# The last layer's down product with tokens on partitions, in a kernel of three fused blocks

## The chip, the core and the metric

The kernel runs on one core of one Trainium2 chip. A core has five engines that run their own instruction streams and meet at semaphores: TensorE (PE, matrix products, reading SBUF and writing PSUM), VectorE (DVE), ScalarE (ACT), GpSimd (POOL) and SyncE (SP, which issues the loads here). The metric is the device time of one launch in microseconds, the median of several runs.

## The reference

A sequence of 256 tokens with 1024 features goes through a first block (two kinds of attention, then an expert layer) and a second block of two layers with modulation. The change touches only the end of the second layer and the final norm. Cut to that, the reference computes

```python
for i in range(2):                       # layer 0: attention, layer 1: convolution
    mod_l = jnp.split((silu_c @ ada_w[i] + ada_b[i])[:, None, :], 6, axis=-1)
    ...
    x = x + mod_l[2] * y_l
    x = x + mod_l[5] * swiglu(modulate(rmsnorm(x, ffn_norm_g[i]), mod_l[3], mod_l[4]),
                              ffn_w1[i], ffn_w3[i], ffn_w2[i])
return rmsnorm(x, final_g)

def swiglu(h, w1, w3, w2):
    return (jax.nn.silu(h @ w1) * (h @ w3)) @ w2
```

`w1` and `w3` are 1024 x 2816, `w2` is 2816 x 1024; `mod_l[5]` is one row of 1024 factors. All data are float32.

## The kernel before

The activations lie with features on partitions: `x` is 128 x 8 x 256, eight chunks of 128 features by 256 tokens. Weights come from HBM as tiles of 128 x 1024 (512 KB) into a ring of four slots. SP issues the loads in the order of the list `TILES`; a slot is loaded again when its tile has been split.

**Splitting.** Products of full precision are made from parts: ScalarE copies a tile to its rounded high half `wh` (`split_high`, L562), then POOL or VectorE subtracts it from the tile to make the low half `wl` (`split_low`, L571). For the two up tiles of a step, `a` and `b`, POOL does it (for the first few, VectorE), for the down tile `d` VectorE. There are two buffers of each half, so a tile's high half can only be made when the tile two before has been used by PE. Activations have halves too: `hh`, `hl` (together `hb`) and, for the gated values, `fgh`, `fgl`. A product is high x high, plus low activation x high weight, plus high activation x low weight.

**The FFN.** Both layers run `ffn(layer)` on each engine, over 22 tiles `f` of 128 hidden features: three peeled steps, a loop of four times four, three more. In a step PE makes the up products `a` and `b` of `f` and the down product of `f - 1` (`step` in the PE stream). The first two steps (`raw_product`, L788) run on the activations before their norm is known and are rescaled later; the first of them also sums the squares of the norm (`sums=11` for layer 1, L799). Later up products are wide: `wide_product` sends high and low activations as one moving operand of 512 columns through each `wh` chunk (L898), then 256 columns through each `wl` chunk (L901). The down product (`down`, L1293, through `split_product`, L838) takes a 128 x 128 chunk of the weights as stationary operand for each of eight chunks of output features, three times, and moves 256 tokens: 24 matmuls. It sums over all `f` in four banks of PSUM, `acc`, two output chunks to a bank.

ScalarE's stream of the first step (L1833 to L1853) is written out by hand: silu, splits ahead of time (`ahead`), and the high halves of the activations in four pieces (`h_highs`). VectorE makes those pieces and their low halves in between (`normalise`).

**The end.** `last_down` makes the last tile chunk by chunk. As pairs of chunks finish, VectorE multiplies by the modulation column and adds to `x` (L2515), ScalarE squares (norm 12, L1413), PE sums the squares with a matrix of ones (L785), ScalarE takes the inverse root (L1445, L1455), VectorE scales by it and by the final gain (L1954), and SP stores four pieces, each for two chunks (L752).

**Two other places.** In the convolution stage PE issues `keep_busy` products (L915) while it waits. In the expert stage of the first block, PE already makes products with tokens on partitions (L1154): 128 x 128 of the activations stationary, 512 columns of the weights moving; there the sums are copied out of PSUM (L1737) and transposed back (L1176).

Of the kernel before, what the change touches and what calls it, by code (L numbers as in the profile page):

```python
# [38 lines left out]
P = 128  # L39
T = 256  # L40
# [116 lines left out]
def plan_groups():  # L157
    uq, ukv = ([(what, tb, hf) for hf in range(2) for tb in range(TB)] for what in ("uq", "ukv"))
    g = [("norm", 0), ("in", 6), ("lam",), ("in", 7), ("in", 8), ("norm", 1), ("in", 0), ("norm", 2)]
    g += uq + [("in", 1)] + ukv + [("in", 2), ("in", 3), ("in", 4), ("in", 5)]  # L160
    for i, new, one, two_, three, four in attention_rounds():
        if new is not None:
            g.append(("z", new))
        if one is not None:
            g.append(("t", one))
        if new is not None:
            g.append(("qkT", new))
        if three is not None:
# [27 lines left out]
    g.append(("norm", 12))  # L196
    return g
# [9 lines left out]
IN_BANK = (5, 6, 9)  # L207
NORM_CHUNKS = (8, 3, 2, 4, 4, 8, 8, 8, 8, 8, 8, 8, 8)

# [65 lines left out]
def bank_fills(name):  # L275
# [7 lines left out]
          ("pw1_b", 16), ("dw_w", PE_CONV[0] * CONV), ("dw_p", len(PE_CONV) * TAPG * 4), ("dw_b", 8), ("ln_g", 8), ("ln_b", 8), ("pw2_b", 8),  # L283
          ("final_g", 8), ("cc", 16), ("lambdas", 4), ("q_norm", 96), ("k_norm", 96), ("fw", 128)]
CONSTS = [("ident", 128), ("iota", 128), ("ntri", 128), ("nones", 128),
# [12 lines left out]
def build(nc, d):  # L298

    with ExitStack() as ctx:  # L300
# [156 lines left out]
        diag = a4["diag"].rearrange("p (c k n) -> p c k n", k=TAPG, n=P)  # L457
        rep = a4["rep"].rearrange("p (h b n) -> p h b n", h=2, b=4)
        csig = a4["sig"].rearrange("p (b t) -> p b t", b=2)

# [69 lines left out]
        silued = sem("silued")  # L530
        final = sem("final")
        o_done, o_moved = sem("o_done"), sem("o_moved")
        mo_done, mo_moved = sem("mo_done"), sem("mo_moved")
# [105 lines left out]

        X_ADDS = {"ffn0": 8, "pw2": 12, "ffn1": 20}  # L640
        block = ctx.enter_context(nc.Block())
# [3 lines left out]
        def _(sp):  # L645
# [64 lines left out]
            while n < len(TILES):  # L710
# [35 lines left out]
                else:  # L746
                    load(n)
                    n += 1

            for q in range(4):  # L750
                sp.wait_ge(final, q + 1)
                sp.dma_start(d["out"][:, 2 * q:2 * q + 2, :], h[:, 2 * q:2 * q + 2, :]).then_inc(out_stored, 16)  # L752
            sp.wait_ge(out_stored, 64)
# [3 lines left out]
        def _(pe):  # L757
# [30 lines left out]
            def raw_product(n, out, width, start=True, sums=None, turn=0):  # L788
# [6 lines left out]
                for k in range(KC):  # L795
                    if sums is not None and k % 2 == 0:
# [4 lines left out]
                        if k == KC - 2:  # L801
                            fills(last, ("norm", sums))
                        pe.wait_ge(raw_low, 4 * turn + k // 2 + 1)
                    w = wh[:, b, k * P:(k + 1) * P]
# [4 lines left out]
                for k in range(KC):  # L809
                    last = mm(out[:, 0:cols], wl[:, b, k * P:(k + 1) * P], raw_h[:, k, 0:cols], start=False, stop=True,  # L810
                              skip_group_check=True)
                last.then_inc(tile_used, 1)

            def w8(t):
# [466 lines left out]
            def ffn(layer):  # L1281
# [11 lines left out]
                def down(f, it):  # L1293
                    q = NF * layer + f
                    pe.wait_ge(fg_low, q + 1 if it is None else it * FF_UNROLL + (q + 1))
                    split_product(TILE_NO["d", layer, f],
                                  [(acc[c // 2][:, (c % 2) * T:(c % 2 + 1) * T], chunk(c), fgh[:, f % 2, :], fgl[:, f % 2, :])
                                   for c in range(KC)], range(0, KC, 2) if f == 0 else (), it=it, per=per)

                def last_down():  # L1300
# [19 lines left out]
                over_ff(pe, step)  # L1320
                last_down()
                g_at[0] += 2 * NF
# [54 lines left out]
            norm(10, KC)  # L1377
            keep_busy(9)
            fills(features(bank(("pw2", 0)), "pw2", 0, cv, ready=silued), ("pw2", 0))
# [3 lines left out]
            ffn(1)  # L1383
            norm(12, KC)
            assert g_at[0] == len(GROUPS)
# [3 lines left out]
        def _(act):  # L1389
# [431 lines left out]
            def ffn(layer):  # L1821
# [8 lines left out]
                def step(f, it=None):  # L1830
                    b = GROUP_NO["fa", layer, f] % NB
                    raw = f < 2 and it is None
                    if raw:  # L1833
# [13 lines left out]
                        if f == 0:  # L1847
# [89 lines left out]
            logs_ready()  # L1937
            norm(12, x[:, :, :], KC, [], prev=("norm", 11), piece_ready=added(X_ADDS["pw2"], 2))
            rootof(12)


        @block.vector
        def _(dve):
# [501 lines left out]
            def ffn(layer):  # L2445
# [61 lines left out]
                over_ff(dve, step)  # L2507
                if layer == 0:
                    shift_low(3, mod(1, 0))
                for f in range(KC):  # L2510
                    if f < KC - 2:
                        dve.wait_ge(pair_done, 3 * layer + f // 2 + 1)
# [5 lines left out]
                    if layer == 0 and f % 2 and f >= 3:  # L2518
                        dve.wait_ge(x_added, f - 1)
# [93 lines left out]
            ffn(1)  # L2613
            norm(12)
            dve.wait_ge(x_added, X_ADDS["ffn1"])
            for q in range(4):
                apply(x[:, 2 * q:2 * q + 2, :], h[:, 2 * q:2 * q + 2, :], par("final_g")[:, 2 * q:2 * q + 2], 2, final)

# [196 lines left out]
```

## Time and profile before

| what | us |
|---|---|
| median of 3 runs (lowest to highest) | 1694.67 (1693.54 to 1696.02) |
| the profiled execution's own time | 1695.31 |
| its span from first to last instruction | 1693.1 |
| mean granted clock of TensorE in it, share of full | 0.997 |
| TensorE busy | 1655.0 (98%) |
| VectorE busy | 1168.1 (69%) |
| ScalarE busy | 922.9 (55%) |
| GpSimd busy | 756.2 (45%) |

The profile is of one execution. Times in a time line count from the start of its span. Matmuls are pipelined, so the distance between the starts of two matmuls counts, not the duration shown for one. An entry in square brackets at a row's end is the idle time of that engine before the row, and the instruction that ended it.

### The profile page before, as it was taken

The numbers are of one execution on the slowest core, as the hardware profiler recorded it, in microseconds if no ns is written. First come the engines' busy times: TensorE is split into PE (matmuls) and PEld (weight loads), VectorE is DVE, ScalarE is ACT, GpSimd is POOL, SyncE is SP. The second block draws the span as 40 slices with busy tenths as digits, with TensorE's granted clock in tenths as the row PEclk, the third lists the DMA queues.
The fourth block names the chain that finished last, engine by engine and source line by source line (L and its number), as shares of the span: only waits on it lengthen the run. The fifth ranks groups of instructions, "written<-read, shape, count | busy, mean of one in ns | idle before, by whom it ended". The sixth has DMA issues, their size and how long they took to land.

```text
span 1693.1 us, 31046 instructions
## 1 busy us (share of the span) xinstructions
PE 1655.0 (98%) x10698; PEld 1467.9 (87%) x10698; DVE 1168.1 (69%) x2092; ACT 922.9 (55%) x1515; POOL 756.2 (45%) x357
## 2 busy tenths in 40 slices
PE   8999999999999999999999999999999999999998
PEld 8778999988999998888888879968899988789997
DVE  4772289777777777788777876365755579675555
ACT  4573455587666665545455464265555564555554
POOL 4500668888999991000000004403455744235553
PEclk9999999999999999999999999999999999999999
DMA  6303555587555547888888863303555543146553
GB/s 248 99 27 120 168 201 184 185 284 264 180 178 168 181 165 256 287 287 290 291 291 288 289 232 100 98 2 125 174 186 185 184 149 117 62 153 187 186 185 123
DMA packets 86343, 312.38 MB, mean 184 GB/s; under 512 B 9843, under 2 KB 9843, under 8 KB 86131
## 3 DMA queue, kind: packets, MB, share of 16 engines
q1 hardware_dynamic: 85972, 309.38, 54.5%
q0 software_dynamic: 288, 1.97, 0.3%
q8 instruction: 44, 0.72, 0.2%
q14 instruction: 39, 0.31, 0.1%
HBM read 310.26 MB, written 1.05 MB: 184 GB/s over the span
## 4 chain that ended last, share of the span: by engine, by line
PE 84%; DVE 7%; ACT 3%; issue 3%; POOL 1%; DMA 1%; DVEq 0%; SPq 0%; ACTq 0%; POOLq 0%
PE psr L898 17%; PE psr L838 15%; PE psr L1154 10%; PE acc_all L1154 10%; PE psr L901 9%; PE acc_all L838 7%; PE psr L1101 3%; PE psr L1046 2%; PE psr L785 1%; DVE arena L2561 1%; POOL wl L571 1%; DVE wl L571 1%; ACT wh L562 1%; PE psr L933 1%; PE psr L826 1%
## 5 line engine op out<-in xcount | busy, mean ns | idle before, releaser
L571 POOL TENSOR_TENSOR wl<-ring,wh 128x1024 fp32r<-128x1024 f32 x276 | 674.2, 2445 | 556.9 <-ACT wh L562 541.5
L562 ACT ACTIVATE wh<-ring 128x1024 fp32r<-128x1024 f32 x470 | 494.7, 1054 | 300.0 <-PE psr L838 150.5
L898 PE MATMUL psr<-hb,wh 128*128 128x512 f32 x1344 | 343.6, 397 | 0.7 <-DVE hb L1982 0.7
L571 DVE TENSOR_TENSOR wl<-ring,wh 128x1024 fp32r<-128x1024 f32 x194 | 240.4, 1239 | 61.2 <-ACT wh L562 60.1
L898 PEld LDWEIGHTS psr<-hb,wh 128*128 128x128 f32 x1344 | 240.8, 189 | 45.7 <-DVE hb L1982 2.3
L838 PE MATMUL psr<-hb,wh 128*128 128x256 f32 x1600 | 213.4, 286 | 6.4 <-DVE hb L1979 3.7
L838 PEld LDWEIGHTS psr<-hb,wh 128*128 128x128 f32 x1600 | 200.7, 192 | 10.5 <-DVE hb L1979 4.5
L901 PEld LDWEIGHTS psr<-hb,wl 128*128 128x128 f32 x1344 | 182.7, 190 | 15.9 <-DVE wl L571 1.7
L1154 PE MATMUL psr<-wh,hb 128*128 128x512 f32 x504 | 196.1, 389 | 0.0
L1154 PE MATMUL acc_all<-wh,hb 128*128 128x512 f32 x504 | 196.1, 389 | 0.0
L901 PE MATMUL psr<-hb,wl 128*128 128x256 f32 x1344 | 187.7, 282 | 1.0 <-DVE wl L571 0.8
L2655 POOL DMA_DIRECT2D arena<-in_consts x1 | 0.8, 754 | 361.1 <-DVE x L2359 361.1
L1711 ACT ACTIVATE hb<-arena 128x256 fp32r (+1 forms) x126 | 52.6, 418 | 167.9 <-PE acc_all L1154 167.9
L838 PE MATMUL psr<-hb,wl 128*128 128x256 f32 x800 | 113.0, 284 | 0.7 <-POOL wl L571 0.7
L1154 PEld LDWEIGHTS psr<-wh,hb 128*128 128x128 f32 x504 | 94.6, 188 | 19.7
L1154 PEld LDWEIGHTS acc_all<-wh,hb 128*128 128x128 f32 x504 | 94.6, 188 | 19.7
L2203 DVE SCALAR_TENSOR_TENSOR sq<-sq,acc_all 128x1024 f32<-128x1024 f32 x91 | 110.6, 1216 | 0.4
L838 PEld LDWEIGHTS psr<-hb,wl 128*128 128x128 f32 x800 | 103.4, 192 | 1.3 <-POOL wl L571 1.1
L1154 PE MATMUL psr<-wl,hb 128*128 128x512 f32 x252 | 98.0, 389 | 0.0
L1154 PE MATMUL acc_all<-wl,hb 128*128 128x512 f32 x252 | 98.0, 389 | 0.0
L2505 DVE TENSOR_TENSOR fgl<-arena,fgh 128x256 fp32r<-128x256 f32 x40 | 81.2, 2029 | 21.2 <-ACT fgh L1866 21.2
L2269 DVE TENSOR_TENSOR lanes<-psr,lanes 128x256 f32<-128x256 f32 x88 | 37.4, 425 | 73.5 <-ACT lanes L1667 73.4
(373 smaller groups left out, 2722.6 us busy)
## 6 DMA issues: line engine op xcount, KB each, us to landing
ring<-in_peer_u SPq DMA_DIRECT2D x128, 512.0 KB, 3.5
ring<-in_peer_v SPq DMA_DIRECT2D x128, 512.0 KB, 5.1
sq<-in_ada_w SPq DMA_DIRECT2D x91, 512.0 KB, 4.1
ring<-in_ffn_a SPq DMA_DIRECT2D x44, 512.0 KB, 4.0
ring<-in_ffn_b SPq DMA_DIRECT2D x44, 512.0 KB, 3.4
ring<-in_ffn_d SPq DMA_DIRECT2D x44, 512.0 KB, 3.5
ring<-in_pw SPq DMA_DIRECT2D x24, 512.0 KB, 3.6
ring<-in_w_in SPq DMA_DIRECT2D x18, 512.0 KB, 3.4
```

The source lines that it names most:

```text
L562: nc.scalar.activation(wh[:, q % 2, :], ring[:, s, :], ACT.Copy).then_inc(high_ready, 1)
L571: eng.tensor_tensor(wl[:, q % 2, :], ring[:, n % NS, :], wh[:, q % 2, :], ALU.subtract)\
L838: return mm(out, w, a, start=start, stop=stop, skip_group_check=True)
L898: mm(ps[:, :], wh[:, b, chunk(k)], hb[:, k, :, :], start=(k == 0), stop=False, skip_group_check=True)
L901: last = mm(ps[:, 0:T], wl[:, b, chunk(k)], hh[:, k, :], start=False, stop=(k == KC - 1), skip_group_check=True)
L1046: last = mm(ps[:, m * T:(m + 1) * T], w[:, k, m * P:(m + 1) * P], mixed[:, k0 + k, :], start=(k0 + m + k == 0), stop=(k0 + k == 7), skip_g ...
L1101: last = mm(psr[b][:, g * P:(g + 1) * P], oneA[:, i, g, :], oneB[i][:, g, :], start=True, stop=True)
L1154: last = mm(sums[2 * tb + half][:, :], act_part[:, tb * P:(tb + 1) * P], weights[:, w, half * 512:(half + 1) * 512], start=start, stop=sto ...
L1711: A(dst, part, ACT.Copy).then_inc(c_high, 1)
L2203: STT(out=w, in0=w, scalar=1.0, in1=c_rows[0], op0=ALU.mult, op1=ALU.mult, accum_out=ada[:, m, 0:1]).then_inc(ada_used, 1)
L2269: drains(TT(rights[c % 4], psr[GROUP_NO["uw", c] % NB][:, 0:T], rights[c % 4], ALU.add), ("uw", c))
L2505: TT(fgl[:, f % 2, :], fg[:, f % 2, :], fgh[:, f % 2, :], ALU.subtract).then_inc(fg_low, 1)
```

## The change

In layer 1 alone the down product puts tokens on partitions. For each of two blocks of 128 tokens and each of two halves of 512 output features, a 128 x 128 piece of the activations is the stationary operand and 512 columns of the weights move: 4 matmuls for each of the three parts, 12 for a tile. A bank of `acc` holds one block and one half.

What follows from the new layout:

- `x` is transposed by PE (`x_rows`, 16 transposes within the first product of layer 1's FFN) into `acc`; ScalarE copies the four banks out to `result` in its first step of the FFN, and the first down product waits for each bank's copy (`rows_moved`).
- The modulation factors are spread to a row over all partitions by 8 small products of PE in the place of `keep_busy(9)`, and ScalarE copies them to `gate_row` (128 x 1024) after the high halves for the second pointwise product.
- The final gain comes as a 512 KB array `final_row` of 128 equal rows, by one more load on SP's queue.
- After the last tile VectorE multiplies the sums by `gate_row` and adds `result`, per block and half; ScalarE squares with an accumulator over the row, and makes the inverse root of one column; VectorE scales by it and by `final_row`. Norm 12 on PE is gone. The stores are again four, of 128 x 512.

`gate_row`, `final_row` and `result` lie where the convolution's diagonals were. The core of the diff:

```diff
@@ SP
+                    if TILES[n - 1] == ("a", 1, 2):
+                        drained(sp, ("conv", PE_CONV[-1]))
+                        sp.dma_start(final_row, d["final_row"]).then_inc(row_loaded, 16)
...
             for q in range(4):
+                tb, part = q // 2, slice(q % 2 * 512, (q % 2 + 1) * 512)
                 sp.wait_ge(final, q + 1)
-                sp.dma_start(d["out"][:, 2 * q:2 * q + 2, :], h[:, 2 * q:2 * q + 2, :]).then_inc(out_stored, 16)
+                sp.dma_start(d["out"][tb * P:(tb + 1) * P, part], result[:, tb, part]).then_inc(out_stored, 16)
@@ PE, raw_product
                         if k == KC - 2:
                             fills(last, ("norm", sums))
+                        if sums == 11:
+                            x_rows(k)
+                            x_rows(k + 1)
                         pe.wait_ge(raw_low, 4 * turn + k // 2 + 1)
...
+            def x_rows(c):
+                pe.wait_ge(row_in, 1)
+                pe.wait_ge(x_added, X_ADDS["ffn0"] + c // 2 + 1)
+                for tb in range(TB):
+                    last = nc.tensor.transpose(acc[2 * tb + c // 4][:, c % 4 * P:(c % 4 + 1) * P],
+                                               x[:, c, tb * P:(tb + 1) * P], ident)
+                if c == KC - 1:
+                    last.then_inc(rows_made, 1)
@@ PE, down
+                    if layer == 1:
+                        token_product(f, it)
+                        return
...
+                def token_product(f, it):
+                    n = TILE_NO["d", 1, f]
+                    b = split_no(n) % 2
+                    def products(acts, weights, start=False, stop=False):
+                        for tb in range(TB):
+                            for half in range(2):
+                                if start:
+                                    pe.wait_ge(rows_moved, 2 * tb + half + 1)
+                                last = mm(acc[2 * tb + half][:, :], acts[:, f % 2, tb * P:(tb + 1) * P],
+                                          weights[:, b, half * 512:(half + 1) * 512], start=start, stop=stop,
+                                          skip_group_check=True)
+                        return last
+                    pe.wait_ge(high_ready, at(it, per, split_no, n) + 1)
+                    products(fgh, wh, start=(f == 0))
+                    products(fgl, wh)
+                    low_ready(pe, n, it, per)
+                    products(fgh, wl, stop=True).then_inc(tile_used, 1)
+                def last_token_product():
...
+                    for tb in range(TB):
+                        for acts, weights in ((fgh, wh), (fgl, wh), (fgh, wl)):
+                            for half in range(2):
+                                last = mm(...)
+                        last.then_inc(block_done, 1)
@@ PE, before the second pointwise product, and the end
-            keep_busy(9)
+            pe.wait_ge(rep_moved, 4 * len(PE_CONV))
+            for c in range(KC):
+                last = mm(acc[c // 4][:, c % 4 * P:(c % 4 + 1) * P], ada[:, 48 + 40 + c, 0:1].broadcast_to([P, P]), ident,
+                          start=True, stop=True)
+            last.then_inc(row_spread, 1)
...
             ffn(1)
-            norm(12, KC)
@@ ACT, ffn step 0, after the fourth h_highs
+                        if f == 0 and layer == 1:
+                            act.wait_ge(rows_made, 1)
+                            drained(act, ("conv", PE_CONV[-1]))
+                            for n in range(4):
+                                A(result[:, n // 2, n % 2 * 512:(n % 2 + 1) * 512], acc[n][:, :], ACT.Copy)\
+                                    .then_inc(rows_moved, 1)
@@ ACT, after mixed_high(cv, q), and the end
+            act.wait_ge(row_spread, 1)
+            A(gate_row, acc_all[:, 0:D], ACT.Copy).then_inc(row_in, 1)
...
-            norm(12, x[:, :, :], KC, [], prev=("norm", 11), piece_ready=added(X_ADDS["pw2"], 2))
-            rootof(12)
+            for tb in range(TB):
+                for half in range(2):
+                    part = slice(half * 512, (half + 1) * 512)
+                    act.wait_ge(block_sums, 2 * tb + half + 1)
+                    st.do(A(sq[:, half * 512:(half + 1) * 512], result[:, tb, part], ACT.Square,
+                            accum_out=small[:, 16 + 2 * half:17 + 2 * half]))
+                st.do(A(small[:, 17:18], small[:, 16:17], ACT.Identity, bias=small[:, 18:19]))
+                st.do(A(small[:, 17:18], small[:, 17:18], ACT.Ln, scale=1.0 / D, bias=eps))
+                A(small[:, 20 + tb:21 + tb], small[:, 17:18], ACT.Exp, scale=-0.5).then_inc(token_root, 1)
@@ DVE, the end
+            def block(tb):
+                dve.wait_ge(block_done, tb + 1)
...
+                for half in range(2):
+                    TT(acc[2 * tb + half][:, :], acc[2 * tb + half][:, :], gate_row[:, parts[half]], ALU.mult)\
+                        .then_inc(dve_step, 1)
...
+                for half in range(2):
+                    dve.wait_ge(dve_step, n0 + half + 1)
+                    TT(result[:, tb, parts[half]], acc[2 * tb + half][:, :], result[:, tb, parts[half]], ALU.add)\
+                        .then_inc(block_sums, 1)
+            def rows(tb):
+                dve.wait_ge(token_root, tb + 1)
+                dve.wait_ge(row_loaded, 16)
+                dve.wait_ge(block_sums, 2 * tb + 2)
+                for half in range(2):
+                    part = slice(half * 512, (half + 1) * 512)
+                    STT(out=result[:, tb, part], in0=result[:, tb, part], scalar=small[:, 20 + tb:21 + tb],
+                        in1=final_row[:, part], op0=ALU.mult, op1=ALU.mult).then_inc(final, 1)
+            block(0)
+            block(1)
+            rows(0)
+            rows(1)
```

## Rows read from the trace of the kernel before

**Rows 1.** The page, part 4: shares of the chain that ended last.

```profile
PE 84%; DVE 7%; ACT 3%; issue 3%; POOL 1%; DMA 1%; DVEq 0%; SPq 0%; ACTq 0%; POOLq 0%
```

**Rows 2.** Timeline, one step of layer 1's loop: start, us, engine, line, work.

```profile
1633.99 0.28 PE L838 MATMUL acc_all<-fgh,wh 128*128 128x256 f32 x1
...
1635.60 2.41 POOL L571 TENSOR_TENSOR wl<-ring,wh 128x1024 fp32r<-128x1024 f32 x1 [3.38 <-ACT wh L562]
...
1636.88 2.00 PE L898 MATMUL psr<-hb,wh 128*128 128x512 f32 x8
...
1638.72 1.11 PE L901 MATMUL psr<-hb,wl 128*128 128x256 f32 x8
...
1642.46 0.28 PE L838 MATMUL acc_all<-fgh,wh 128*128 128x256 f32 x1
```

**Rows 3.** Timeline, expert stage, one tile of products with tokens on partitions.

```profile
900.14 0.39 PE L1154 MATMUL psr<-wh,hb 128*128 128x512 f32 x1
...
902.86 0.39 PE L1154 MATMUL psr<-wh,hb 128*128 128x512 f32 x1
```

**Rows 4.** Chain of waits, first product of layer 1's FFN: start, us, what.

```profile
1489.92 1.10 PE psr L799 x4
...
1498.38 0.97 PE psr L810 x8
```

**Rows 5.** Timeline, start of layer 1's FFN, first down product.

```profile
1504.91 0.28 PE L838 MATMUL acc_all<-fgh,wh 128*128 128x256 f32 x1
...
1507.78 1.86 PE L898 MATMUL psr<-hb,wh 128*128 128x512 f32 x6
...
1508.90 1.04 ACT L562 ACTIVATE wh<-ring 128x1024 fp32r<-128x1024 f32 x1
...
1515.40 0.36 PE L838 MATMUL acc_all<-fgh,wh 128*128 128x256 f32 x1 [0.29 <-ACT wh L562]
```

**Rows 6.** Timeline, end of the expert stage: bank copies and transposes.

```profile
992.88 0.60 ACT L1737 ACTIVATE arena<-psr 128x512 f32<-128x512 f32 x1 [4.13 <-PE acc_all L1154]
...
993.38 0.59 ACT L1737 ACTIVATE arena<-acc_all 128x512 f32<-128x512 f32 x1
...
993.76 1.94 PE L1176 MATMUL psr<-cst,arena 128*128 128x128 f32 x16 [0.97 <-DVE arena L2354]
```

**Rows 7.** Timeline of PE in two other stages, with idle time before.

```profile
17.88 0.74 PE L838 MATMUL psr<-hb,wh 128*128 128x256 f32 x4 [2.24 <-DVE hb L1979]
...
1147.06 1.96 PE L1269 MATMUL psr<-arena,ones 128*128 128x512 f32 x4 [1.71 <-DVE arena L2421]
```

**Rows 8.** Windows: stretch, us, busy by engine, granted clock (third last), DMA.

```profile
18.00:20.00 2.00, 2.00 (x13) 2.00 (x14) 2.00 (x2) 0.00 (x0) 2.00 (x1) 0.68 0.75 264
20.00:22.00 2.00, 2.00 (x11) 2.00 (x11) 1.79 (x8) 1.06 (x1) 0.87 (x2) 0.50 0.33 84
...
1146.00:1148.00 2.00, 0.94 (x3) 0.49 (x4) 1.78 (x3) 2.00 (x4) 0.79 (x1) 1.00 0.00 0
```

**Rows 9.** Timeline around the last convolution and the second pointwise product.

```profile
1457.36 1.28 DVE L2585 SCALAR_TENSOR_TENSOR arena<-psr,arena 128x512 f32<-128x512 f32 x2
...
1470.52 0.22 ACT L1402 ACTIVATE raw_h<-ada 128x8 fp32r<-128x8 f32 x1
...
1473.33 0.63 ACT L1413 ACTIVATE sq<-x 128x512 f32<-128x512 f32 x1 [2.60 <-DVE x L2605]
```

**Rows 10.** Timeline, the kernel's end.

```profile
1679.67 0.38 PE L1308 MATMUL acc_all<-fgh,wh 128*128 128x256 f32 x1 [0.31 <-DVE fgl L2505]
...
1687.26 3.25 DVE L1954 SCALAR_TENSOR_TENSOR sq<-x,prm,lanes 128x256 f32<-128x256 f32 x8 [3.34 <-ACT lanes L1455]
1688.16 2.71 SPq L752 DMA_DIRECT2D out<-sq  x4
```

**Rows 11.** Line L1800 by form: ns min/median/max, first and last start.

```profile
L1800 ACT ACTIVATE arena<-psr,stat x24: 677/686/692, 1107.6 to 1138.7; 128x512 f32<-128x512 f32 x24
L1800 ACT ACTIVATION_READ_ACCUMULATOR arena<-psr,stat x24: 192/198/213, 1108.2 to 1139.3; 128x1 f32 x24
```

More of the change, by code:

```diff
@@ L195, in plan_groups @@
     g += [(x, 1, f) for f in range(NF) for x in ("fa", "fb")]
-    g.append(("norm", 12))
     return g
@@ L207 @@
 IN_BANK = (5, 6, 9)
-NORM_CHUNKS = (8, 3, 2, 4, 4, 8, 8, 8, 8, 8, 8, 8, 8)
+NORM_CHUNKS = (8, 3, 2, 4, 4, 8, 8, 8, 8, 8, 8, 8)
 def squares_before(k):
@@ L283 @@
           ("pw1_b", 16), ("dw_w", PE_CONV[0] * CONV), ("dw_p", len(PE_CONV) * TAPG * 4), ("dw_b", 8), ("ln_g", 8), ("ln_b", 8), ("pw2_b", 8),
-          ("final_g", 8), ("cc", 16), ("lambdas", 4), ("q_norm", 96), ("k_norm", 96), ("fw", 128)]
+          ("cc", 16), ("lambdas", 4), ("q_norm", 96), ("k_norm", 96), ("fw", 128)]
 CONSTS = [("ident", 128), ("iota", 128), ("ntri", 128), ("nones", 128),
@@ L458, in build @@
         rep = a4["rep"].rearrange("p (h b n) -> p h b n", h=2, b=4)
+        gate_row, final_row = (a4["diag"][:, n * D:(n + 1) * D] for n in range(2))
+        result = a4["diag"][:, 2 * D:4 * D].rearrange("p (b n) -> p b n", b=TB)
         csig = a4["sig"].rearrange("p (b t) -> p b t", b=2)
@@ L531, in build @@
         final = sem("final")
+        row_spread, row_in, row_loaded = sem("row_spread"), sem("row_in"), sem("row_loaded")
+        rows_made, rows_moved, block_done = sem("rows_made"), sem("rows_moved"), sem("block_done")
+        block_sums = sem("block_sums")
+        token_root = sem("token_root")
         o_done, o_moved = sem("o_done"), sem("o_moved")
@@ L638, in over_ff @@
                 step(f)
-        X_ADDS = {"ffn0": 8, "pw2": 12, "ffn1": 20}
+        X_ADDS = {"ffn0": 8, "pw2": 12}
         block = ctx.enter_context(nc.Block())
@@ L1298, in down @@
                                    for c in range(KC)], range(0, KC, 2) if f == 0 else (), it=it, per=per)
+                def token_product(f, it):
[16 more added lines that the diff above has]
+                def last_token_product():
+                    n = TILE_NO["d", 1, NF - 1]
+                    b, f = split_no(n) % 2, (NF - 1) % 2
+                    pe.wait_ge(fg_low, NF * (layer + 1))
+                    pe.wait_ge(high_ready, split_no(n) + 1)
+                    low_ready(pe, n)
+                    for tb in range(TB):
+                        for acts, weights in ((fgh, wh), (fgl, wh), (fgh, wl)):
+                            for half in range(2):
+                                last = mm(acc[2 * tb + half][:, :], acts[:, f, tb * P:(tb + 1) * P],
+                                          weights[:, b, half * 512:(half + 1) * 512], start=False, stop=(weights is wl),
+                                          skip_group_check=True)
+                        last.then_inc(block_done, 1)
                 def last_down():
@@ L1320, in ffn @@
                 over_ff(pe, step)
-                last_down()
+                if layer == 0:
+                    last_down()
+                else:
+                    last_token_product()
                 g_at[0] += 2 * NF
@@ L2507, in ffn @@
                 over_ff(dve, step)
-                if layer == 0:
-                    shift_low(3, mod(1, 0))
+                if layer == 1:
+                    return
+                shift_low(3, mod(1, 0))
                 for f in range(KC):
                     if f < KC - 2:
-                        dve.wait_ge(pair_done, 3 * layer + f // 2 + 1)
+                        dve.wait_ge(pair_done, f // 2 + 1)
                     else:
@@ L2517, in ffn @@
                         .then_inc(x_added, 1)
-                    if layer == 0 and f % 2 and f >= 3:
+                    if f % 2 and f >= 3:
                         dve.wait_ge(x_added, f - 1)
@@ L2613, in _ @@
             ffn(1)
[L2614 to L2617, printed above, removed]
+            dve.wait_ge(row_in, 1)
+            dve.wait_ge(rows_moved, 4)
+            def block(tb):
+                dve.wait_ge(block_done, tb + 1)
+                parts = [slice(half * 512, (half + 1) * 512) for half in range(2)]
+                n0 = st.n
+                for half in range(2):
+                    TT(acc[2 * tb + half][:, :], acc[2 * tb + half][:, :], gate_row[:, parts[half]], ALU.mult)\
+                        .then_inc(dve_step, 1)
+                    st.n += 1
+                for half in range(2):
[14 more added lines that the diff above has]
+            rows(1)
         @block.gpsimd
@@ L2775 @@
         "dw_b": _columns(a["od_dw_b_2"]), "ln_g": _columns(a["od_ln_g_2"]), "ln_b": _columns(a["od_ln_b_2"]),
-        "pw2_b": _columns(a["od_pw2_b_2"]), "final_g": _columns(a["final_g_2"]),
+        "pw2_b": _columns(a["od_pw2_b_2"]),
         "cc": np.stack([a["c_2"][0], a["c_ctx_2"]], 1).reshape(KC, P, 2).transpose(1, 0, 2).reshape(P, 16),
@@ L2789 @@
         "consts": c1, "consts2": c2, "chunks": chunks,
+        "final_row": np.ascontiguousarray(np.broadcast_to(a["final_g_2"], (P, D))),
         "params": np.ascontiguousarray(np.concatenate([params[n] for n, _ in PARAMS], 1)),
@@ L2810 @@
          for n, v in arrays.items()}
-    d["out"] = nc.dram_tensor("out_0", (P, KC, T), F32, kind="ExternalOutput").ap()
+    d["out"] = nc.dram_tensor("out_0", (T, D), F32, kind="ExternalOutput").ap()
     build(nc, d)
     r = _run(nc, [{f"in_{n}": v for n, v in arrays.items()}], core_ids=[0])
-    return np.ascontiguousarray(r.results[0]["out_0"].transpose(2, 1, 0).reshape(1, T, D))
+    return np.ascontiguousarray(r.results[0]["out_0"].reshape(1, T, D))
```

## Prediction

> **What bounds the kernel now.** I read the shares of the chain that ended last first, then the time line of the layer that the change touches, step by step. The chain is TensorE (PE) for 84% [rows 1]: the kernel goes as fast as PE issues, and other engines count only where PE waits for them. One step of layer 1's FFN lasts 1642.46 - 1633.99 = 8.47 us [rows 2]. Of it the down product takes 1636.88 - 1633.99 = 2.89 us (24 matmuls of 256 columns, 0.120 us apart) and the two up products the other 5.58; PE has no wait in it. So there are three places to price: the steps, where PE's pitch decides; the start of this FFN, where work is added; and the end, where PE, VectorE (DVE) and ScalarE (ACT) take turns. The sum is made against the profiled execution (span 1693.1 us, 1695.31 with what lies around it) and its difference is put on the median, 1694.67.
>
> **The steps: a gain of 3.2 us.** The new down product has 12 matmuls of 512 columns in place of 24 of 256, with the activations as stationary operand. The expert stage already issues exactly this form: 12 matmuls, half of a 1024-wide row each, with waits between the groups. One tile of it takes 902.86 - 900.14 = 2.72 us, 0.227 us a matmul [rows 3]. So a step gains 2.89 - 2.72 = 0.17 us. It counts for down products 1 to 19, between the first undisturbed one and the last up product: 19 x 0.17 = 3.2 us. Product 20 runs while VectorE prepares product 21, whose start hangs on the last up product, so its 0.17 us is lost; product 0 and product 21 are priced below. What could take the gain is the splitting of weights behind it: GpSimd (POOL) ends a low half at 1638.01 and PE uses it at 1638.72 [rows 2]; with 0.17 us less that leaves 0.5 us, so no new wait. If that cover were gone, all 3.2 us would be lost.
>
> The Trainium skill's page "TensorE: Matmul & The Clock Gate", section "Back-to-back issue gap", speaks against the gain: it gives a warm matmul 262 cycles at 256 columns and 518 at 512. From that page's figures my estimate is 2.62 us for 24 and 2.59 us for 12, a gain of 0.03 us a step and 0.6 us in all instead of 3.2. The two rows above, 0.120 and 0.227 us, disagree with it: here the fixed part of a matmul is larger.
>
> **The residual's transposes: 1.8 us on the path.** 16 transposes of 128x128 go into the first product of layer 1's FFN, ahead of each wait for a low half. From 1489.92 to 1499.35 the chain is PE without a break [rows 4], so nothing hides them; VectorE and ScalarE continue from the end of the product that follows and slip as well. The expert stage's 16 transposes of the same form last 1.94 us, the last one some 0.27 of it: a pitch of 0.11 us, 16 x 0.11 = 1.8 us [rows 6]. Bounds: 0.9 if some fall into waits, 3.6 if each takes two passes.
>
> **The first down product: 3.3 us of new wait.** This is the costly place. Times here are those of before, without the 1.8 us. Before, down product 0 starts at 1504.91 and the wide up products follow from 1507.78, slowly, because VectorE still makes the low halves of the activations; down product 1 starts at 1515.40 [rows 5]. Now product 0 may only start a bank when ScalarE has copied the transposed residual out of it, and ScalarE comes to the copies after the last high half, where at 1508.90 it began a split [rows 5]. Copies of 128x512 start 0.50 us apart and last 0.60 [rows 6]: banks are free at 1509.50, 1510.00, 1510.50 and 1511.00. PE therefore stands still for some 4.6 us, starts the fourth matmul at 1511.05, and after nine pitches of 0.227 us comes to the wide products at 1513.09. Their halves are all ready by then, so they run at full speed: 5.58 us, and down product 1 starts at 1518.67. That is 1518.67 - 1515.40 = 3.3 us late. Queued behind the copies on ScalarE are the next high half (its buffer is free only after product 0, 1513.25, so it does not wait for the copies themselves), the second silu, the gate and the split for down product 1; I get 1518.1 for that split, still ahead of PE. Bounds: 2.3 if the copies are quicker or come a piece earlier, 4.3 if that ScalarE chain ends 1 us after PE asks for it.
>
> **The clock: 1.0 us.** PE stood still for 2.24 us before 17.88 [rows 7], and the granted clock then fell from 1.00 to 0.68 and 0.50 (half is the lower level, 1.2 GHz) over 18 to 22 us: (0.32 + 0.50) x 2 / 0.5 = 3.3 us at half clock [rows 8]. After 1.71 us, at 1147.06, it stayed at 1.00 [rows 7, 8]. A stand of 4.6 us should make it fall. 3.3 us at half clock cost 1.65 us of PE work if all of it is needed, nothing if it lies in the stand itself or over the first four matmuls, which follow the copies anyway. I take 1.0 of 0 to 1.65.
>
> **What I cost at nothing.** The modulation row: 8 small products replace 9 filler products while PE waits for the silu. ScalarE's copy of 128x1024 (near a split of that size, 1.04 us [rows 5]) lies in the 2.60 us in which ScalarE waits for VectorE before the first square of the residual [rows 9]. VectorE in turn waits for a small ScalarE operation, at 1470.52, that now stands behind the copy [rows 9]; if that cover is gone it costs up to 1.04, so bounds 0 to 1.04. The final gain's row, 512 KB more on SP's queue, goes out behind the third up tile's load and ahead of loads that are still waiting for their slot; bounds 0 to 0.3. POOL's queue gets nothing new.
>
> **The end: 1.15 us less.** Before, the last tile starts at 1679.67 and the last scaled piece is made at 1690.51, 10.84 us later; the store takes the remaining 2.59 to the end of the span [rows 10]. Now, from the tile's start: six products, 5 x 0.227 + 0.39, and a handover, 1.57. VectorE then does four 128x512 operations per block, two in 1.28 us [rows 9], so 0.60 apart: block 0's sums at 3.45 and 4.05, block 1's at 5.85 and 6.45. ScalarE squares each half: the accumulator is read 0.6 us after the start and takes 0.20 [rows 11], with a handover 0.84; three one-column steps of 0.22 [rows 9] and a handover make 0.78. Block 1's root is there at 6.8 + 0.84 + 0.78 = 8.4, the two scalings end at 9.7. The stores are of the same size. 10.84 - 9.7 = 1.15 us. Bounds: 0 if each step hands over more slowly, 2 if the squares overlap.
>
> **Sum.** -3.2 + 1.8 + 3.3 + 1.0 - 1.15 = +1.75 us. Forecast 1694.67 + 1.75 = 1696.4 us: no change that can be told, since a difference under 0.2% (3.4 us) is about what a measurement of this kernel can't tell from none.
>
> **Rivals.**
> - *The steps don't get shorter*, because the splits on POOL and VectorE come late and PE waits out what it saves, 8.47 us as before: for it, that only 0.5 us is left at POOL; against it, PE's unbroken steps. It loses 3.2: 1699.6, slower. Chance 0.10.
> - *The clock stays low* for two such stretches, because PE resumes in steps of 0.50 us: 3.3 in place of 1.0, 1698.7, slower. For it, rows 8's fall; against it, that the fall there ended under steady work. Chance 0.10.
> - *512 columns cost twice 256*, so the change does nothing to the steps: 12 x 2 x 0.120 = 2.88 us as before, 0 in place of -3.2, 1699.6, slower. Against it stand the expert stage's rows [rows 3]. The Trainium skill's page named above comes near this case. Chance 0.04.
> - *Faster*: two matmuls in a row have the same stationary operand here, and the product goes at the pace of a load, 0.19 us instead of 0.227: 12 x 0.19 = 2.28, 0.61 a step, 11.6 us in all, 1688.0. It decides from a pitch of about 0.205 on, where the steps' gain passes 8.3 us. Against it: the expert stage loads its operand twice in the same way and keeps 0.227 [rows 3]. Chance 0.06.
> - *My forecast*, 0.70. The bounds of the transposes (-0.9, +1.8), the first product (-1, +1), the clock (-1, +0.65) and the end (-0.85, +1.15), taken as independent (root of the sum of squares, 1.9 and 2.5), give it a range of its own of 1694.5 to 1698.9. About 0.08 of the 0.70 lies over 0.2% slower, 0.01 over 0.2% faster.
>
> Together: slower 0.10 + 0.10 + 0.04 + 0.08 = 0.32, faster 0.06 + 0.01 = 0.07, same the remaining 0.61. The range 1692.7 to 1700.0 takes all bounds at their low end at once (-3.75) below, and above the slower rivals with a little on top; the fast rival is left out.
>
> **What the changed kernel's profile would show.** Down products of layer 1 at 12 matmuls and 2.72 us, steps of 8.30 us; 16 transposes adding 1.8 us to the first product; PE waiting some 4 to 5 us for ScalarE's copies before the first down product, and a granted clock under 1.00 just after; the last scaling 9.7 us after the last tile's start. I am wrong if PE does not wait there, if a step lasts under 8.2 us or 8.47 us, or if down product 1 starts less than 3 or more than 8 us later than before.

## The result, and the profile after

The changed kernel takes 1697.04 us (median of 15 runs, 1696.14 to 1699.88); the kernel before took 1695.1 us in the 15 runs beside them (1693.35 to 1697.49). The ratio is 1.0017, with a 95% interval of 1.0010 to 1.0023: 1.9 us slower, inside the 0.2% that the prediction called no change. The profiled execution took 1696.76 us, its span is 1694.6 us, TensorE's mean granted clock 0.995.

The page after, part 4, the shares of the chain that ended last:

```profile
PE 84%; DVE 7%; ACT 4%; issue 3%; POOL 1%; DVEq 1%; DMA 0%; SPq 0%; ACTq 0%; POOLq 0%
```

The bound is what it was [rows 1]. So nearly everything can be read from PE's time line, in the three places that were priced.

**One step of the loop.** The time line after; columns as in [rows 2].

```profile
1637.33 1.09 PE L1334 MATMUL acc_all<-wh,fgh 128*128 128x512 f32 x4
...
1638.95 2.40 POOL L576 TENSOR_TENSOR wl<-ring,wh 128x1024 fp32r<-128x1024 f32 x1 [3.35 <-ACT wh L567]
...
1640.08 1.98 PE L920 MATMUL psr<-hb,wh 128*128 128x512 f32 x8
...
1641.89 1.12 PE L923 MATMUL psr<-hb,wl 128*128 128x256 f32 x8
...
1645.64 0.63 PE L1334 MATMUL acc_all<-wh,fgh 128*128 128x512 f32 x2
```

The down product takes 1640.08 - 1637.33 = 2.75 us for 12 matmuls (2.89 for 24 before), the step 1645.64 - 1637.33 = 8.31 us (8.47 before [rows 2]). No PE row has an idle time before it. POOL ends a low half at 1638.95 + 2.40 = 1641.35, 0.54 us ahead of PE's use of it at 1641.89.

**The start of layer 1's FFN.** The chain of waits first (start, us, what), then PE's and ScalarE's time lines and the windows (stretch, us, busy by engine, granted clock third last, DMA), all of the changed kernel:

```profile
1488.96 1.10 PE psr L808 x4
1490.06 0.44 PE acc_all L831 x4
...
1491.84 0.44 PE acc_all L831 x4
...
1493.62 0.44 PE acc_all L831 x4
...
1495.40 0.44 PE acc_all L831 x4
```

```profile
1504.73 1.12 PE L822 MATMUL psr<-raw_h,wl 128*128 128x258 f32 x8
1510.41 2.17 PE L1334 MATMUL acc_all<-wh,fgh 128*128 128x512 f32 x4 [4.56 <-ACT arena L1922]
1512.38 1.91 PE L1334 MATMUL acc_all<-wh,fgl 128*128 128x512 f32 x4
1514.08 1.15 PE L1334 MATMUL acc_all<-wl,fgh 128*128 128x512 f32 x4
1515.07 1.99 PE L920 MATMUL psr<-hb,wh 128*128 128x512 f32 x8
...
1519.69 1.11 PE L923 MATMUL psr<-hb,wl 128*128 128x256 f32 x8
1520.96 1.16 PE L1334 MATMUL acc_all<-wh,fgh 128*128 128x512 f32 x4 [0.16 <-ACT wh L567]
```

```profile
1506.16 0.91 ACT L1543 ACTIVATE hb<-sq,ada 128x256 fp32r<-128x256 f32 x2 [1.50 <-DVE sq L2047]
...
1508.88 0.91 ACT L1543 ACTIVATE hb<-sq,ada 128x256 fp32r<-128x256 f32 x2 [0.86 <-DVE sq L2047]
1509.69 2.04 ACT L1922 ACTIVATE arena<-acc_all 128x512 f32<-128x512 f32 x4
```

```profile
1508.00:1510.00 2.00, 0.00 (x0) 0.00 (x0) 1.82 (x6) 1.14 (x4) 0.00 (x0) 1.00 0.67 248
1510.00:1512.00 2.00, 1.59 (x4) 0.98 (x5) 1.97 (x5) 1.73 (x4) 0.00 (x0) 0.70 0.04 14
1512.00:1514.00 2.00, 2.00 (x6) 1.60 (x6) 0.86 (x3) 0.00 (x0) 0.00 (x0) 0.50 0.53 156
1514.00:1516.00 2.00, 2.00 (x10) 1.57 (x9) 0.00 (x0) 0.67 (x1) 0.00 (x0) 0.95 0.26 107
```

The transposes (L831) stand in the chain four times with 0.44 us, 1.76 in all. PE then stands still for 4.56 us, and what it waits for is ScalarE's copies (L1922), which come after the last high half (L1543). The granted clock falls to 0.70 and 0.50 as PE resumes. Down product 1 starts 1520.96 - 1488.96 = 32.00 us after the first product of this FFN; before it was 1515.40 - 1489.92 = 25.48 [rows 4, 5]. So this place lost 6.52 us.

**The end.** The time line after:

```profile
1682.21 0.72 PE L1354 MATMUL acc_all<-wh,fgh 128*128 128x512 f32 x2 [0.44 <-DVE fgl L2585]
...
1690.47 0.20 ACT L2019 ACTIVATE small<-small 128x1 f32<-128x1 f32 x1
1690.71 1.41 DVE L2717 SCALAR_TENSOR_TENSOR arena<-arena,small 128x512 f32<-128x512 f32 x2 [0.51 <-ACT small L2019]
```

The last scaling ends at 1690.71 + 1.41 = 1692.12, 9.91 us after the last tile's start, where it was 10.84 [rows 10]; the store takes 2.48 us more in place of 2.59.

**The account.** From the first product of this FFN to the end of the span it was 1693.1 - 1489.92 = 203.18 us and is 1694.6 - 1488.96 = 205.64: 2.46 us more. That is +6.52 at the start, -3.02 in the steps (down products 1 to 20 start 157.91 us apart, 160.93 before), and -1.04 at the end (0.93 and 0.11). The first product itself comes 0.96 us earlier; it lay between 1488.8 and 1491.8 in the eight profiled executions of this study, with no order that follows the kernels. That spread comes from stages that the change does not touch. The sums of squares that PE makes ahead of the second pointwise product, and of all that was added, show it (before, then after):

```profile
1457.72 3.69 PE L785 MATMUL psr<-sq,ones 128*128 128x256 f32 x16 [0.26 <-ACT sq L1413]
```

```profile
1456.84 3.69 PE L794 MATMUL psr<-sq,ones 128*128 128x256 f32 x16 [0.26 <-ACT sq L1478]
```

From there to the first product of this FFN it was 1489.92 - 1457.72 = 32.20 us and is 1488.96 - 1456.84 = 32.12 (32.12 to 32.25 in all eight executions). So distances are compared from that product on.

### The profile page after: what moved, and what is told of

Read it like the earlier page. It is cut to its first block, busy times and chain, and to the rows that moved or that the text cites. A ratio compares the mean times of both kernels' runs of the same rounds, so it can differ in the third digit from the quotient of the medians.

```text
span 1694.6 us, 30534 instructions
## 1 busy us (share of the span) xinstructions
PE 1651.5 (97%) x10432; PEld 1453.6 (86%) x10432; DVE 1168.6 (69%) x2088; ACT 927.4 (55%) x1528; POOL 755.6 (45%) x357
## 4 chain that ended last, share of the span: by engine, by line
PE 84%; DVE 7%; ACT 4%; issue 3%; POOL 1%; DVEq 1%; DMA 0%; SPq 0%; ACTq 0%; POOLq 0%
PE psr L920 17%; PE psr L860 15%; PE psr L1176 10%; PE acc_all L1176 10%; PE psr L923 9%; PE acc_all L860 4%; PE psr L1123 3%; PE acc_all L1334 3%; PE psr L1068 2%; DVE arena L2642 1%; POOL wl L576 1%; ACT wh L567 1%; PE psr L794 1%; DVE wl L576 1%; PE psr L955 1%
## 5 line engine op out<-in xcount | busy, mean ns | idle before, releaser
L567 ACT ACTIVATE wh<-ring 128x1024 fp32r<-128x1024 f32 x470 | 494.9, 1054 | 301.2 <-PE psr L860 149.8
```

The lines of the kernel that those rows point to most:

```text
L567: nc.scalar.activation(wh[:, q % 2, :], ring[:, s, :], ACT.Copy).then_inc(high_ready, 1)
```

## The experiments

All are edits of the changed kernel. The runs of the kernel before beside them gave 1695.22 us (27 runs; for transposes late and no residual 1694.99, 21 runs). The table is from the traces, in us: how long after the first product of this FFN down products 0 and 1 start, what it is from down product 1 to the end of the span, and the sum against the 203.18 of before; then the change of the measured median.

| kernel | product 0 | product 1 | 1 to end | trace | median |
|---|---|---|---|---|---|
| before | 14.99 | 25.48 | 177.70 | | |
| changed | 21.45 | 32.00 | 173.64 | +2.46 | +1.9 |
| copies early | 16.73 | 27.24 | 173.64 | -2.30 | -3.0 |
| transposes late | 19.68 | 30.33 | 173.55 | +0.70 | +1.0 |
| both moved | 16.71 | 25.48 | 173.64 | -4.06 | -5.3 |
| wait filled | 21.46 | 30.93 | 173.56 | +1.31 | +0.9 |
| no residual | 14.96 | 25.47 | 173.60 | -4.11 | -3.0 |
| 256 columns | 21.45 | 32.77 | 176.66 | +6.25 | +5.8 |

**Copies early.** ScalarE makes the four copies before the third high half, in place of after the fourth.

```diff
+                            if layer == 1:
+                                act.wait_ge(rows_made, 1)
...
+                                    A(result[...], acc[n][:, :], ACT.Copy).then_inc(rows_moved, 1)
                             h_highs(turn, shift, (2,))
...
-                        if f == 0 and layer == 1:
-                            act.wait_ge(rows_made, 1)
...
```

> ScalarE's four copies of the transposed residual move ahead of the third piece of high halves, right behind the split for the first down product; nothing else is changed. The changed kernel stood at +1.9 us to the kernel before. Theory (the first down product waits for copies that come too late): ScalarE is idle for 1.5 us at that place, so TensorE waits under 0.6 us before down product 0 instead of 4.7, the granted clock stays at 1.00, and down product 1 starts some 4.7 us earlier: -2.7 us to the kernel before. Rival (the 2.0 us of copies have to be paid by ScalarE's chain wherever they stand): 2.0 us of the 4.8 stay, -0.9 us to the kernel before.

Measured: 1692.17 us (11 runs), ratio 0.9983 (0.9974 to 0.9992). ScalarE's and PE's time lines of this kernel:

```profile
1504.92 2.04 ACT L1919 ACTIVATE arena<-acc_all 128x512 f32<-128x512 f32 x4
1506.84 0.92 ACT L1543 ACTIVATE hb<-sq,ada 128x256 fp32r<-128x256 f32 x2
```

```profile
1506.05 1.46 PE L1334 MATMUL acc_all<-wh,fgh 128*128 128x512 f32 x4
...
1516.56 1.16 PE L1334 MATMUL acc_all<-wh,fgh 128*128 128x512 f32 x4 [0.30 <-ACT wh L567]
```

The copies now take the 1.50 us that ScalarE spent waiting for VectorE ahead of the third high half. They last 2.04 us, so that half starts 0.32 us later, counted from the first product (1506.84 - 1489.32 = 17.52, 1506.16 - 1488.96 = 17.20 in the changed kernel); ScalarE's next wait for VectorE, 0.86 us there, takes that up. PE's stand is gone, the granted clock is 1.00 in every window from 1500 to 1518 us, and down product 1 comes 4.76 us earlier (32.00 to 27.24). What is left over the kernel before is 27.24 - 25.48 = 1.76 us: the transposes, and nothing for the copies.

**Both moved.** The same, and the 16 transposes go from the first up product to between `a` and `b` of step 1.

```diff
-                        if sums == 11:
-                            x_rows(k)
-                            x_rows(k + 1)
...
                     up("a", f, it, ...)
+                    if layer == 1 and f == 1 and it is None:
+                        for c in range(KC):
+                            x_rows(c)
                     up("b", f, it)
```

> The copies as in the run before, and the 16 transposes move from the first product of the FFN to between its third and fourth (a and b of f = 1). Theory (in the first product nothing hides them, since VectorE and ScalarE go on from the end of the second; later TensorE has some 1.6 us of waits for VectorE's low halves that they can fill): another 1.5 us less than with the copies alone, -4.2 us to the kernel before. Rival (TensorE's work has to be paid wherever it stands): the same as with the copies alone, -2.7 us.

Measured: 1689.87 us (8 runs), ratio 0.9971 (0.9960 to 0.9982), the fastest kernel here by its median; the interval overlaps those of copies early and no residual. PE's time line of it:

```profile
1501.39 1.91 PE L828 MATMUL acc_all<-cst,x 128*128 128x128 f32 x16
...
1505.99 1.09 PE L1331 MATMUL acc_all<-wh,fgh 128*128 128x512 f32 x4
...
1514.76 1.17 PE L1331 MATMUL acc_all<-wh,fgh 128*128 128x512 f32 x4 [0.27 <-ACT wh L567]
```

Product 0 is still 1.72 us later than before, product 1 is not later at all: 8.77 us lie between them, 10.49 before, where PE waited in that stretch for VectorE's and ScalarE's pieces. The transposes now take that time.

**Transposes late.** The transposes' edit alone; the copies stay after the fourth high half.

```diff
-                        if sums == 11:
-                            x_rows(k)
-                            x_rows(k + 1)
...
+                    if layer == 1 and f == 1 and it is None:
+                        for c in range(KC):
+                            x_rows(c)
                     up("b", f, it)
```

> The 16 transposes alone are moved, from before the first up products of the layer's FFN to between a and b of its second expert step; ScalarE's four copies stay where the changed kernel has them, behind the split. Theory (two prices that add: 1.74 us of TensorE for the transposes, and about 4.8 us for the copies' lateness at the first down product, clock included): the transposes now run ahead of the late point, so the first down product still starts when the copies end, 15.0 + 4.7 us or so after the first product of the FFN less the 1.74 that the chain on ScalarE does not win; ScalarE's chain starts 1.74 earlier, so the whole moves up by 1.74 less what the transposes now push in front of b1: first product to second down product about 30.3 to 32.0, time 0 to 1.7 under the changed kernel, 1695.3 to 1697.0. Rival (the transposes are the trigger of the wait, by the late start of ScalarE's chain): with them moved the first down product starts within 1 us of the before kernel's offset of 14.99 from the first product, the clock stays at 1.00, and the time is near that with both moved, 1690.

Measured: 1696.03 us (11 runs), ratio 1.0000 (0.9991 to 1.0009). PE's time line and the windows:

```profile
1509.70 2.16 PE L1331 MATMUL acc_all<-wh,fgh 128*128 128x512 f32 x4 [2.81 <-ACT arena L1922]
...
1520.35 1.15 PE L1331 MATMUL acc_all<-wh,fgh 128*128 128x512 f32 x4 [0.17 <-ACT wh L567]
```

```profile
1510.00:1512.00 2.00, 2.00 (x5) 1.30 (x5) 1.93 (x5) 1.02 (x3) 0.00 (x0) 0.57 0.00 0
1512.00:1514.00 2.00, 2.00 (x7) 1.52 (x6) 0.18 (x1) 0.00 (x0) 0.00 (x0) 0.58 0.86 238
```

The rival, that the early transposes cause the wait, falls. Product 1 comes 1.67 us earlier than in the changed kernel, which is the price of the transposes, and the rest of the loss, 30.33 - 25.48 = 4.85 us, stays. The two prices add: 1.76 or 1.67 for the transposes, 4.76 or 4.85 for the late copies, whichever is taken first. A stand of 2.81 us, too, was enough for the clock to fall.

**Wait filled.** 18 products of ones by ones, into a bank that is free, ahead of down product 0's wait (the trace counts two matmuls for each, 36).

```diff
+                    if f == 0:
...
+                        for _ in range(18):
+                            mm(psr[b2][:, 0:P], ones, ones, start=True, stop=True)
                     pe.wait_ge(high_ready, at(it, per, split_no, n) + 1)
```

> Nothing is moved; TensorE fills its 4.7 us of waiting before down product 0 with 18 small products into a free bank. Theory (the fall of the clock after the wait costs 1.1 us in down product 0, which takes 4.7 us, and some more in what ScalarE does after it): the granted clock stays at 1.00, down product 0 takes 3.5 us, and the kernel stands at +0.6 us to the kernel before. Rival (down product 0 is paced by the copies and the clock costs nothing): +1.9 us as the changed kernel.

Measured: 1696.09 us (11 runs), ratio 1.0003 (0.9994 to 1.0012). PE's time line and two of the windows:

```profile
1505.55 4.18 PE L1343 MATMUL psr<-ones 128*128 128x128 f32 x36
1510.27 1.88 PE L1334 MATMUL acc_all<-wh,fgh 128*128 128x512 f32 x4 [0.54 <-ACT arena L1927]
...
1513.85 1.99 PE L920 MATMUL psr<-hb,wh 128*128 128x512 f32 x8
```

```profile
1510.00:1512.00 2.00, 1.73 (x5) 0.87 (x6) 1.97 (x5) 1.59 (x4) 0.00 (x0) 1.00 0.00 0
1512.00:1514.00 2.00, 2.00 (x10) 1.64 (x9) 0.71 (x3) 0.00 (x0) 0.00 (x0) 1.00 0.60 174
```

The products take what the wait would have taken (21.46 us to product 0, as in the changed kernel), and the granted clock is 1.00 in every window from 1500 to 1518 us. Product 0 takes 1513.85 - 1510.27 = 3.58 us in place of 1515.07 - 1510.41 = 4.66. So the clock's part of the loss is 1.08 us by the trace; the medians differ by 0.95, which their intervals alone would not tell from nothing.

**256 columns.** The new layout, but 24 matmuls of 256 columns.

```diff
-                            for half in range(2):
+                            for quarter in range(4):
+                                half, part = quarter // 2, quarter % 2
...
```

> Down products 0 to 20 of the layer move 256 columns of the weights at a time, 24 matmuls in place of 12; layout, operands and all else as in the changed kernel. Theory (the gain of a step comes from the width, since 24 x 0.120 = 2.88 us against 12 x 0.227 = 2.72): steps of 8.47 us again instead of 8.31, 3.1 us more than the changed kernel, +5.0 us to the kernel before. Rival (the gain comes from the layout, whatever the width): steps of 8.31 us, +1.9 us.

Measured: 1700.99 us (8 runs), ratio 1.0032 (1.0021 to 1.0042). PE's time line:

```profile
1515.19 1.91 PE L1335 MATMUL acc_all<-wh,fgl 128*128 128x256 f32 x8
1516.89 1.91 PE L1335 MATMUL acc_all<-wl,fgh 128*128 128x256 f32 x8
1518.60 2.14 PE L920 MATMUL psr<-hb,wh 128*128 128x512 f32 x8
...
1533.08 1.12 PE L1335 MATMUL acc_all<-wh,fgh 128*128 128x256 f32 x8
...
1535.96 2.00 PE L920 MATMUL psr<-hb,wh 128*128 128x512 f32 x8
...
1541.55 1.12 PE L1335 MATMUL acc_all<-wh,fgh 128*128 128x256 f32 x8
```

The step is 8.47 us again, the down product 2.88. From product 1 to the end it is 176.66 us, 1.04 less than before: the whole gain of the steps is gone and exactly the gain of the end is left. The width of the matmul is what shortens the steps, not the layout. In its profiled execution the clock also stayed low for longer at the start. The windows:

```profile
1512.00:1514.00 2.00, 0.78 (x3) 0.81 (x4) 1.81 (x5) 2.00 (x6) 0.00 (x0) 0.51 0.39 156
1514.00:1516.00 2.00, 2.00 (x10) 2.00 (x10) 1.63 (x5) 0.54 (x2) 0.00 (x0) 0.50 0.11 27
1516.00:1518.00 2.00, 2.00 (x12) 2.00 (x11) 0.00 (x0) 0.00 (x0) 0.00 (x0) 0.50 0.65 236
1518.00:1520.00 2.00, 2.00 (x10) 1.79 (x10) 0.00 (x0) 1.10 (x2) 0.00 (x0) 0.79 0.00 0
```

Product 1 comes 0.77 us later than in the changed kernel, of which the narrower matmuls of product 0 explain 24 x 0.120 - 12 x 0.229 = 0.13 at most. So some 0.6 us of the 6.25 in the table goes with the clock of that one execution and not with the width.

**No residual.** No transposes, no copies, no waits for them; the last addition takes the modulation row, so the output lacks the residual.

```diff
-                        if sums == 11:
-                            x_rows(k)
-                            x_rows(k + 1)
...
-                                    pe.wait_ge(rows_moved, 2 * tb + half + 1)
+                                    pe.wait_ge(row_in, 1)
...
-                                A(result[:, n // 2, n % 2 * 512:(n % 2 + 1) * 512], acc[n][:, :], ACT.Copy)\
-                                    .then_inc(rows_moved, 1)
...
-                    TT(result[:, tb, parts[half]], acc[2 * tb + half][:, :], result[:, tb, parts[half]], ALU.add)\
+                    TT(result[:, tb, parts[half]], acc[2 * tb + half][:, :], gate_row[:, parts[half]], ALU.add)\
...
```

> The residual is left out of the output: no transposes to rows, no copies of them by ScalarE, no waits for them, and the last addition takes the modulation row instead (the same operation at the same size). The rest is as in the changed kernel. Theory (the residual's way to token rows costs 6.5 us in the changed kernel, and nothing more than a fraction of a us once both parts are moved): first product to second down product 25.5 us as before and as with both moved, time 1689 to 1690.5, within 1 us of the kernel with both moved (1689.87). Rival (the moved version still pays for the 16 transposes, 1.9 us of TensorE in the stage): 1.5 to 2 us below it, 1688.

Measured: 1692.03 us (11 runs), ratio 0.9982 (0.9973 to 0.9991). PE's time line:

```profile
1505.39 1.09 PE L1331 MATMUL acc_all<-wh,fgh 128*128 128x512 f32 x4
...
1515.90 1.16 PE L1331 MATMUL acc_all<-wh,fgh 128*128 128x512 f32 x4 [0.29 <-ACT wh L567]
```

By the trace it is the kernel with both moved: 25.47 and 25.48 us to product 1, 173.60 and 173.64 from there. So once both are moved, the residual's way to token rows costs nothing that the trace shows. The medians don't repeat this: 1692.03 lies above the 1689 to 1690.5 that was expected and 2.2 us over 1689.87, with intervals that overlap. The profiled executions put 1.15 us of such a difference ahead of the first product (it starts at 1490.43 here and at 1489.28 there). What the rest is stays open.

## Why the prediction was right

| term | predicted | measured | from |
|---|---|---|---|
| steps | -3.2 | -3.02 | time lines; 256 columns takes it away |
| transposes | +1.8 | +1.76, +1.67 | chain; copies early, transposes late |
| first down product's wait | +3.3 | +3.7 | 4.76 less the clock |
| clock | +1.0 | +1.08 | wait filled |
| end | -1.15 | -1.04 | time lines; 256 columns leaves it |
| sum | +1.75 | +2.46 | medians: +1.9 |

The forecast was 1696.4 us, the measured median 1697.04. Of the 0.6 us between them 0.4 is the median before, 1694.67 from 3 runs and 1695.1 from 15. By the trace the misses of the terms sum to 0.7 us; that the medians moved by 1.9, within 0.2 us of the forecast change, is luck, since the interval of the ratio reaches from 1.7 to 3.9 us.

**Steps.** The form was read from another stage [rows 3] at 0.227 us a matmul and runs here at 2.75 / 12 = 0.229. POOL's cover of 0.5 us was there, 0.54, so the first rival did not come. Two rivals on the pitch fall with the same rows: 512 columns do not cost twice 256, and the second matmul on one operand does not go faster. The estimate from the figures of the Trainium skill's page "TensorE: Matmul & The Clock Gate", section "Back-to-back issue gap", was a gain of 0.6 us. The measurement decides, at 3.02.

**Transposes.** Nothing hid them, as predicted: they are in the chain with their full pitch of 0.11 us. Where PE has waits later, they are hidden (both moved).

**First down product.** The mechanism was the predicted one: the copies stand behind the last high half, PE stands for 4.56 us (4.6 predicted), then runs without a wait up to down product 1 because everything else has become ready. The size was 0.4 us short. The copies begin where they were expected (1509.69 - 1488.96 = 20.73 us after the first product; 1508.90 - 1489.92 plus the transposes' 1.76 is 20.74), but down product 0 comes 0.1 us later than worked out. The other 0.3 is ScalarE's split for down product 1, which I had ready ahead of PE: PE's last group before it starts at 1519.69 and takes 8 x 0.120 = 0.96, and product 1 starts at 1520.96, 0.31 us after that, released by that split (L567).

**Clock.** It fell after the stand, as predicted from [rows 7, 8]. The size is luck: 1.0 was a choice within 0 to 1.65, and no row led to that choice. The other half of that reading, that a wait of 1.71 us leaves the clock at 1.00 [rows 7, 8], does not hold in every execution. In the changed kernel's profile the clock fell around the same wait in the same stage (PE's time line, then the window):

```profile
1146.16 4.46 PE L1291 MATMUL psr<-arena,ones 128*128 128x512 f32 x6 [1.71 <-DVE arena L2501]
```

```profile
1146.00:1148.00 2.00, 1.84 (x2) 0.84 (x3) 2.00 (x3) 1.71 (x3) 1.68 (x1) 0.50 0.00 0
```

It did so in six of the eight profiled executions; in those of the kernel before and of wait filled it stayed at 1.00. The rival that the clock stays low for two such stretches falls for the profiled execution. For the others it is not shown: three of the 15 took 1699.3 to 1699.9 us, at a mean granted clock of 0.993 (0.995 in the profiled one), and no trace shows them.

**End.** ScalarE's root for block 1 is there 8.50 us after the tile's start (8.4 predicted), and the two scalings take 1.41 us (1.3), together 9.91 in place of 9.7.

**The parts at nothing.** The copy of the modulation row took 1.00 us at 1468.23, and ScalarE still waited 1.93 us for VectorE before the first square (2.60 before [rows 9]). The small ScalarE operation behind the copy did come later, 1470.54 - 1456.84 = 13.70 us after the sums of squares in place of 1470.52 - 1457.72 = 12.80, and the first square 0.24 later; the first product of the FFN came no later (32.12 and 32.20), so it was hidden. The gain's row was issued at 1494.0 and landed 6.1 us later, with nobody waiting for it.

So the change gives 4.06 us where it was expected to be good, in the steps and at the end, and gives back 6.52 us in one place, 4.76 of them for the order of four copies on ScalarE.

## What to carry to other kernels

A new layout needs its operands in the new layout, and that work lands at one point of the stream: price that point by itself, wait by wait, since here it ate more than 19 steps gained. Before adding work to an engine's hand-written order, look for where that engine already waits (ScalarE's 1.50 us, PE's waits between two down products): in those places the same copies and transposes cost nothing that the trace shows. The matmul pitch could be taken over from another stage of the same kernel, where the form was the same (0.227 there, 0.229 here). A reading of the clock from one profile can't be taken over so: the same wait left it alone in one execution and not in another.

## What the runs showed of the hardware

At the lower clock, 1.2 GHz, no fixed part of a matmul shows: in product 0 of the changed kernel, four matmuls of 512 columns start 1514.08 - 1512.38 = 1.70 us after the four before, 0.425 each, against 0.229 at the full clock, a factor of 1.86 and not 2. With 256 columns, eight take the same 1516.89 - 1515.19 = 1.70 us there, 0.213 each. So the advantage of 512 columns, 0.16 us a step, exists only at the full clock. The Trainium skill's page "TensorE: Matmul & The Clock Gate", section "Back-to-back issue gap", has the formula N / 1.2 ns for N columns at the lower clock; my estimate by it for 512 columns, 427 ns, agrees with 0.425. Its 216 ns for the full clock does not agree with 0.229.

The clock's fall lasted for about as long in two kernels with stands of different length: (0.30 + 0.50 + 0.05) x 2 / 0.5 = 3.4 us after the stand of 4.56 us, and (0.43 + 0.42) x 2 / 0.5 = 3.4 us after that of 2.81. With 256 columns it lasted (0.49 + 0.50 + 0.50 + 0.21) x 2 / 0.5 = 6.8 us after a stand of the same 4.56. Neither the stand nor the width is needed for the longer fall. In that same execution the clock was also low for 6.8 us in two earlier stages that no edit touches, (0.25 + 0.50 + 0.50 + 0.46) x 2 / 0.5 over 16 to 24 us and (0.30 + 0.50 + 0.50 + 0.41) x 2 / 0.5 over 1146 to 1154 us. In that of copies early it was low for 6.8 us over 1144 to 1152 us, (0.46 + 0.50 + 0.50 + 0.25) x 2 / 0.5, around the wait of 1.71 us, where the changed kernel's was low for (0.11 + 0.50 + 0.25) x 2 / 0.5 = 3.4. What decides between the two lengths is not shown. Such earlier falls may be part of why the first product of this FFN starts at different times: it starts earliest in wait filled (1488.81 us, 3.4 us of low clock ahead of it) and latest with 256 columns (1491.77, 13.6).
